# Up-projection's copies, splits and taps ordered over two chunks, and the mixer's tile sums moved to GpSimd

**Profile.** How to read it: one execution, slowest core, us unless ns; L and a number is a source line. 1 busy time by engine, 2 the same in 40 slices (tenths; PEclk the granted TensorE clock), 3 DMA queues, 4 the chain that set the end, 5 groups by cost and what they waited for, 6 DMA issues and landing times. The chain is left out here.

```text
span 1516.6 us, 21813 instructions
## 1 busy us (share of the span) xinstructions
PE 1373.8 (91%) x8208; PEld 676.8 (45%) x8208; DVE 940.8 (62%) x1749; ACT 535.9 (35%) x862; POOL 410.9 (27%) x425
## 2 busy tenths in 40 slices
PE   2799999889999879799998899999999989999986
PEld 1455555545555434244433444444444444444432
DVE  8566666736656748576645776157761577615767
ACT  3312122146656721042214544035440354403422
POOL 6301110134243305124413332014320133201226
PEclk9999999989999988899999999999999999999998
DMA  7101101038567758430003221012210122101202
GB/s 230 42 29 57 29 29 33 11 93 154 114 136 154 146 127 257 168 134 8 8 20 91 62 84 42 1 47 79 84 42 0 49 77 84 43 0 44 81 8 112
DMA packets 183735, 114.05 MB, mean 75 GB/s; under 512 B 83551, under 2 KB 168495, under 8 KB 183367
## 3 DMA queue, kind: packets, MB, share of 16 engines
q1 hardware_dynamic: 183631, 112.65, 28.1%
HBM read 83.77 MB, written 10.15 MB: 62 GB/s over the span
## 5 line engine op out<-in xcount | busy, mean ns | idle before, releaser
L1848 PE MATMUL PS<-all_MT,all_WS 128*128 128x512 f16 x1056 | 246.8, 385 | 29.6 <-ACT ffn_UC L2015 28.2
L1905 PE MATMUL PS<-ffn_WD,ffn_HG 128*128 128x512 f16 x1032 | 225.8, 381 | 4.1 <-POOL ffn_HG L2093 4.1
L1848 PE MATMUL PS<-all_HT,all_WS 128*128 128x512 f16 x792 | 187.1, 382 | 2.8 <-PEq L1415 2.8
L477 PE MATMUL PS<-all_WS,all_HT 128*128 128x512 f16 x768 | 173.6, 383 | 4.8 <-SPq L431 4.8
L1848 PEld LDWEIGHTS PS<-all_MT,all_WS 128*128 128x128 f16 x1056 | 103.1, 100 | 157.4 <-ACT ffn_UC L2015 37.1
L1905 PEld LDWEIGHTS PS<-ffn_WD,ffn_HG 128*128 128x128 f16 x1032 | 101.2, 98 | 127.9 <-POOL ffn_HG L2093 4.5
L838 PE MATMUL PS<-all_WS,all_HT 128*128 128x384 f16 x768 | 134.4, 333 | 2.7 <-SPq L731 2.7
L2093 POOL TENSOR_TENSOR ffn_HG<-ffn_C,ffn_HG 128x1032 f16<-128x1032 f32 x22 | 47.3, 2149 | 292.5 <-ACT ffn_HG L2004 292.5
L2137 DVE SCALAR_TENSOR_TENSOR ffn_C<-ffn_UC,all_CWS,ffn_C 128x512 f32<-128x512 f32 (+1 forms) x88 | 106.8, 1214 | 28.6 <-ACT ffn_C L2048 27.1
L1848 PEld LDWEIGHTS PS<-all_HT,all_WS 128*128 128x128 f16 x792 | 75.9, 98 | 96.0 <-issue 7.4
L477 PEld LDWEIGHTS PS<-all_WS,all_HT 128*128 128x128 f16 x768 | 75.7, 99 | 91.1 <-SPq L431 5.2
(11 more groups left out here) (269 smaller groups left out, 2193.3 us busy)
## 6 DMA issues: line engine op xcount, KB each, us to landing
all_WS<-in_w_down SPq DMA_DIRECT2D x22, 512.0 KB, 3.4
ffn_F<-in_w_up SPq DMA_DIRECT2D x21, 512.0 KB, 4.0
ffn_F<-in_w_up SPq DMA_DIRECT2D x42, 256.0 KB, 4.6
all_STG<-in_w_in SPq DMA_DIRECT2D x32, 256.0 KB, 3.4
all_STG<-in_w_in SPq DMA_DIRECT2D x32, 192.0 KB, 3.2
samples_KC<-in_cache_k_win SPq DMA_DIRECT2D x24, 256.0 KB, 3.6
all_HRES<-in_x_prompt SPq DMA_DIRECT2D x8, 512.0 KB, 7.7
out<-attention_QKV SPq DMA_DIRECT2D x64, 64.0 KB, 1.6
```

The costliest lines, as they stand in the source:

```text
L477: mm = nc.tensor.matmul(Z(p, s)[:n], HT[:, a, k, s * P:s * P + n], WS[:, slot, b, k, :], start=(k == 0 and (a, b) == (0, 0)), stop=(k == K ...
L1848: mm = nc.tensor.matmul(out, UW[:, u, a, s, k], rhs(b, k), start=(start and k == ks[0] and (a, b) == (0, 0)), stop=(stop and k == ks[-1] a ...
L1905: mm = nc.tensor.matmul(db[:, half], HG[:, a, l, t * P:(t + 1) * P], WD[:, b, l, half * 512:(half + 1) * 512], start=(l == 0 and (a, b) == ...
```

**Timings so far.**

| what | before |
|---|---|
| median of 3 executions | 1509.16 us (1508.36 to 1517.0) |
| the profiled execution's own time, and its span | 1518.44 us, 1516.6 us |
| granted TensorE clock, mean | 0.97 |
| busy: TensorE matmul, VectorE, ScalarE, GpSimd | 1373.8 (91%), 940.8 (62%), 535.9 (35%), 410.9 us (27%) |
| first feed-forward product / first down-projection of group 1 | 791.90 us / 927.81 us |
| a chunk in which TensorE never waited (991.54 to 1010.68 us) | 19.14 us |
| the chunk after it (1010.68 to 1031.54 us) | 20.86 us |

**Computes.**

```python
def conv_ffn(h, prefix, w_up, conv_w, conv_b, w_down):
    T = h.shape[1]
    u = h @ w_up                                  # 1024 -> 2 x 2816
    up = jnp.concatenate([prefix.astype(u.dtype), u], axis=1)
    c = conv_b + sum(conv_w[j] * up[:, j:j + T] for j in range(CONV_W))
    a, g = jnp.split(c, 2, axis=-1)
    return (a * jax.nn.gelu(g)) @ w_down, up[:, T:]

def channel_and_embed(h, mix, p, prefix, ln1_g, ln1_b, w_up, conv_w, conv_b, w_down,
                      w_ple_gate, w_ple_proj, ln2_g, ln2_b):
    h1 = layer_norm(ALPHA * h + mix, ln1_g, ln1_b)
    f, conv_state = conv_ffn(h1, prefix, w_up, conv_w, conv_b, w_down)
    e = jax.nn.sigmoid(h1 @ w_ple_gate) * (p @ w_ple_proj)
    return layer_norm(ALPHA * h1 + f + e, ln2_g, ln2_b), conv_state
```

**Patch.** Mixer stage: the sums and differences of the transposed row tiles, from which the feed-forward stage's `TH` is split, were made from PSUM by ScalarE (`save`), VectorE (`diff`) and GpSimd (`diff`); now GpSimd alone makes them, from the f16 high and low parts in SBUF. ScalarE's `t_high` and VectorE's `t_low` move one to two iterations later, and TensorE's transposition no longer waits for `saved` and `t_diff`. GpSimd's power for the next tile (`deviation`) goes ahead of this tile's addition.

Feed-forward stage: on ScalarE the gate half of the convolution's first tap (`tap_g`) of a chunk stands in the next chunk's step, ahead of the first copy; the split of the up weights follows the first copy, that of the weight sums stands between the second and third copy, and that of the down weights between the taps. On VectorE the gate sum, the sample taps and the gate taps of a chunk stand in the next chunk's step. The value taps of the lower half begin before the third partial product is done. The down weights are loaded ahead of the up weights. In the last group three row tiles instead of two start ahead of the last chunk. Cut to its core:

```diff
...
+            RS = SPARE[:, 0, 0:2].rearrange("p s n -> p (s n)")
...
                         pe.wait_ge(h1_ready, BASE + t + 1)
                         if t:
                             pe.wait_ge(lo_ready, BASE + t)
-                            pe.wait_ge(saved, BASE + min(t, HALF))
-                        if t > HALF:
-                            pe.wait_ge(t_diff, BASE + t - HALF)
...
-                    def save(t):
-                        act.wait_ge(wlo, BASE + SAVE_AFTER[t])
-                        act.wait_ge(lo_ready, BASE + t + 1)
-                        nc.scalar.activation(SAVE[t], TB.rearrange("p b n -> p (b n)"), ACT.Copy, scale=S_ACT).then_inc(saved, 1)
-
...
                             high(t + 1)
-                        if t + 1 < HALF:
-                            save(t + 1)
...
-                        if HALF <= t + 1 < NT:
-                            t_high(t + 1)
+                        if HALF < t:
+                            t_high(t - 1)
...
                 def _(pool):
                     count_from_base(pool, 2)
+                    def whole(dst, t):
+                        pool.wait_ge(lo_ready, BASE + t + 1)
+                        return nc.gpsimd.tensor_tensor(dst.rearrange("p (k n) -> p k n", n=P), HT[:, 0, :, t * P:(t + 1) * P],
+                                                       HT[:, 1, :, t * P:(t + 1) * P], ALU.add)
+
+                    def save(t):
+                        pool.wait_ge(wlo, BASE + SAVE_AFTER[t])
+                        whole(SAVE[t], t).then_inc(saved, 1)
+
                     def diff(t):
-                        pool.wait_ge(t_diff, BASE + t - HALF + 1)
-                        nc.gpsimd.tensor_tensor(TF[:, 2], TF[:, 1], SAVE[t - HALF][:, 0:512], ALU.subtract)
-                        nc.gpsimd.tensor_tensor(TF[:, 3], SAVE[t - HALF][:, 512:D], TF[:, 1], ALU.subtract).then_inc(t_ready, 1)
-
-                    pool.wait_ge(ln_in, BASE + 32)
-                    for t in range(NT + 1):
+                        u = t - HALF
+                        if u:
+                            pool.wait_ge(t_lo, BASE + u)
+                        else:
+                            pool.wait_ge(up_taken, BASE + 1)
+                        whole(RS, t).then_inc(t_half, 1)
+                        pool.wait_ge(saved, BASE + HALF)
+                        pool.wait_ge(t_half, BASE + 2 * u + 1)
+                        nc.gpsimd.tensor_tensor(TF[:, 2], RS[:, 512:D], RS[:, 0:512], ALU.subtract).then_inc(t_half, 1)
+                        nc.gpsimd.tensor_tensor(TF[:, 0], RS[:, 0:512], SAVE[u][:, 0:512], ALU.subtract)
+                        pool.wait_ge(t_half, BASE + 2 * u + 2)
+                        nc.gpsimd.tensor_tensor(TF[:, 1], TF[:, 2], SAVE[u][:, 0:512], ALU.add).then_inc(t_diff, 1)
+                        pool.wait_ge(t_diff, BASE + u + 1)
+                        nc.gpsimd.tensor_tensor(TF[:, 3], SAVE[u][:, 512:D], TF[:, 1], ALU.subtract).then_inc(t_ready, 1)
+
+                    def deviation(t):
                         n, u = rows(t), t % 2
                         pool.wait_ge(var_ready, BASE + t + 1)
                         nc.gpsimd.tensor_tensor(RSTD[:n, u:u + 1], VE[:n, u:u + 1], EPSC[:n, 0:1], ALU.pow).then_inc(rstd_ready, 1)
+
+                    pool.wait_ge(ln_in, BASE + 32)
+                    deviation(0)
+                    for t in range(NT + 1):
+                        n, u = rows(t), t % 2
+                        if t < NT:
+                            deviation(t + 1)
                         pool.wait_ge(gained, BASE + t + 1)
                         nc.gpsimd.tensor_tensor(HRES[:n, t], HRES[:n, t], LNP[:n, 1], ALU.add).then_inc(h1_ready, 1)
...
+                        if 0 < t <= HALF:
+                            save(t - 1)
                         if t > HALF:
                             diff(t - 1)
...
-                    def diff(t):
-                        dve.wait_ge(saved, BASE + HALF)
-                        if t > HALF:
-                            dve.wait_ge(t_lo, BASE + t - HALF)
-                        nc.vector.scalar_tensor_tensor(TF[:, 0], TB[:, 0], S_ACT, SAVE[t - HALF][:, 0:512], ALU.mult,
-                                                       ALU.subtract).then_inc(t_half, 1)
-                        dve.wait_ge(t_half, BASE + t - HALF + 1)
-                        nc.vector.scalar_tensor_tensor(TF[:, 1], TB[:, 1], S_ACT, TF[:, 0], ALU.mult, ALU.subtract).then_inc(t_diff, 1)
 
...
-                        if HALF <= t < NT:
-                            t_low(t)
                         if t < NT:
                             low(t + 1)
-                        if HALF <= t + 1 < NT:
-                            diff(t + 1)
...
+                            nc.vector.scalar_tensor_tensor(UW[:, 0, 1, 3:7], US, S_W, UW[:, 0, 0, 3:7], ALU.mult,
+                                                           ALU.subtract).then_inc(up_taken, 1)
...
                         add(t)
+                        if HALF < t:
+                            t_low(t - 1)
...
 
                     def down(g):
                         c, n = GROUPS[g][-1], len(GROUPS[g])
+                        ahead = 3 if g == FINAL else 2
                         pe.wait_ge(lo_ready, c)
                         pe.wait_ge(wd_lo, c)
                         tile_part(0, DB[0], range(n - 1), n)
                         pe.wait_ge(s_done, c)
                         tile_part(1, DB[1], range(n - 1), n)
+                        if ahead == 3:
+                            pe.wait_ge(a_done, c + 1)
+                            pe.wait_ge(s_done, c + 1)
+                            tile_part(2, DB[2], range(n - 1), n)
                         pe.wait_ge(lo_ready, c + 1)
                         pe.wait_ge(wd_lo, c + 1)
-                        for t in range(2):
+                        for t in range(ahead):
                             tile_part(t, DB[t], (n - 1,), n).then_inc(downed, 1)
-                        pe.wait_ge(s_done, c + 1)
-                        tile_part(2, DB[2], range(n), n).then_inc(downed, 1)
+                        if ahead == 2:
+                            tile_part(2, DB[2], range(n), n).then_inc(downed, 1)
 
...
+                    def down_high(c):
+                        act.wait_ge(d_in, 16 * (c + 1))
+                        if group_of(c):
+                            act.wait_ge(parts_done, group_of(c))
+                        nc.scalar.activation(WD[:, 0, c % SLOTS], SDOWN, ACT.Copy, scale=S_W).then_inc(d_hi, 1)
+
+                    def tap_g(c):
+                        ch = slice(c + NCH, c + NCH + 1)
+                        act.wait_ge(c22_done, c + 1)
+                        act.wait_ge(c21_done, c + 1)
+                        if c:
+                            act.wait_ge(prod_ready, c)
+                        nc.scalar.activation(C[:, 1, 0:SEQ], UC3[:, 1:3].rearrange("p s n -> p (s n)"), ACT.Identity, scale=CWS[:, 2, ch],
+                                             bias=CW[:, 3, ch]).then_inc(first_g, 1)
+
+                    def tap_a(c, half):
+                        ch = slice(c, c + 1)
+                        if half:
+                            act.wait_ge(p3, c + 1)
+                            nc.scalar.activation(C[:, 0, HS:SEQ], X(c), ACT.Identity, scale=CWS[:, 2, ch], bias=CW[:, 3, ch]).then_inc(first_a1, 1)
+                            return
+                        act.wait_ge(c11_done, c + 1)
+                        if c:
+                            act.wait_ge(lo_ready, c)
+                        nc.scalar.activation(C[:, 0, 0:HS], UC3[:, 0], ACT.Identity, scale=CWS[:, 2, ch], bias=CW[:, 3, ch]).then_inc(first_a0, 1)
+
+                    def tap_samples(c):
+                        act.wait_ge(s_sum, c + 1)
+                        if c:
+                            act.wait_ge(lo_ready, c)
+                            act.wait_ge(prod_ready, c)
+                        for x in range(2):
+                            ch = slice(c + x * NCH, c + x * NCH + 1)
+                            mm = nc.scalar.activation(C[:, x, SEQ:T], W(c)[:, x * NB:(x + 1) * NB], ACT.Identity, scale=CWS[:, 2, ch],
+                                                      bias=CW[:, 3, ch])
+                        mm.then_inc(s_first, 1)
+
                     def step(c, first, last):
-                        g, ch = group_of(c), slice(c, c + 1)
-                        ch_g = slice(c + NCH, c + NCH + 1)
-                        more = c + 1 < NCH
-                        if more:
-                            up_high(c + 1, False)
+                        if not first:
+                            tap_g(c - 1)
                         act.wait_ge(p1, c + 1)
                         if c:
                             act.wait_ge(a_done, c)
                         nc.scalar.activation(UC3[:, 0], X(c), ACT.Copy).then_inc(snap_a, 1)
-                        if more:
```

(117 more changed lines are left out.)

10 lines of the change are left out of this document (3 added, 7 removed).

**Estimate beforehand.** The prediction took TensorE to bound both changed stages: 1509 us, less 25 won in the feed-forward stage, plus 37 lost in the mixer, gave 1521 us. It took 1520 us, range 1502 to 1534.

**After the run.** The kernel now needs 4.5% more time.

The kernel after the change takes 1581.62 us (1575.44 to 1583.73), the kernel before 1511.6 us in the same comparison: a ratio of 1.0453, 95% interval 1.0407 to 1.0498. It is slower by 4.5%. The profiled execution of after spans 1581.9 us, 65.3 us more than before, with a mean granted TensorE clock of 0.957 (before 0.97).

A forecast was written before the change was run, and what follows sets the result against it.

The forecast's parts named there:

- 37 us lost: Mixer: two late transpositions, 13 + 16 us, and 9 us at the stage's end, less 1.7 of waits removed.
- 25 us won: Feed-forward stage: some 13 us won in the first group, 8 in the others, 4 at the end.
- the 1.5 us for the gate sum and the small operations: Feed-forward loop: gate sum and samples on VectorE take 1.5 us of about 20.3 us a chunk.
- Two waits of 15 us in the mixer: Mixer: GpSimd's sums delay the next addition; TensorE's next transposition starts some 15 us late, twice: 13 + 16 us.
- The end of the mixer: Mixer's end: from the last full tile's product the chain takes 16 us, where 7.2 passed: 9 us lost.
- The start of the mixer: Mixer: only 1.7 us of removed waits counted as gain; late transpositions expected from the second tile on.
- TensorE bounds the feed-forward stage, and its 28.2 us of waits for the first copy can be won: Feed-forward stage: TensorE nearly always busy; putting the copy ahead of ScalarE's split removes its 28.2 us of waits.
- The loop of the new order at 20.3 us: Feed-forward stage: new VectorE and ScalarE loop, about 20.3 us a chunk, against 19.1 for TensorE alone and 20.9 before.
- The strongest other way, that all 45 us of the feed-forward's gaps go: Feed-forward loop hides under TensorE's 19.1 us and GpSimd's sums are quicker than their neighbours: 1496 us; chance of faster 0.07.

The follow-up runs named there:

- the better place: Feed-forward stage as after, mixer as before, GpSimd's weight sums waiting until VectorE has written the down weights' low half: 1527.04 us, one execution, against 1530.6 for the feed-forward change alone.

**Why the prediction was wrong: a loop of VectorE and ScalarE, lengthened by collisions with GpSimd, and a power that waits.**

The prediction was 1520 us, with a range of 1502 to 1534; the kernel takes 1581.62 us, against 1511.6 before. The main cause of the loss is GpSimd's in-order stream in the mixer stage: the mixer change alone took 1563.28 us, 48.6 us more than before. The rest is the feed-forward change, which alone took 1530.62 us, 16.0 us more. The prediction had 37 us lost (its own terms, 13, 16 and 9 less 1.7, make 36) and 25 us won. So it had the direction right, through the mixer, and missed 12 us there; the larger error, 41 us, is the feed-forward stage, where it forecast a gain and a loss came. Two of its terms failed: the 1.5 us for the gate sum and the small operations in the feed-forward stage's loop, which took 5.4 us, and the mixer's start, taken as a small gain, where one power held GpSimd for 20 us.

**Two waits of 15 us in the mixer: right.** The step was that GpSimd's sums of a tile stand ahead of the next tile's addition and wait for a low part that VectorE writes only behind the embedding's addition. TensorE waited 14.96 and 14.44 us there, and the products behind ran at half clock for a while (granted clock 0.50, 12.5 us instead of 10.5). The two tiles became 31 us longer, where 29 were forecast. With the sums one tile later in GpSimd's order, and nothing else changed, the two waits fell to 1.7 us and the kernel with the mixer change alone from 1563.3 to 1535.6 us.

**The end of the mixer: right.** 16 us were expected from the last full tile's product to the next stage, as the same chain of passes has to end there, and 17.5 were measured, where 7.2 had passed before.

**The start of the mixer: overlooked.** The prediction took 1.7 us off for waits that the change removes; the stage became 9.5 us longer up to the seventh tile's transposition. The change also puts the power for tile t+1 (the normalization's reciprocal deviation, on GpSimd) ahead of the addition for tile t, and for the third tile this power waits for statistics that VectorE takes behind the weights' splits and the first tile's low part. GpSimd stood 20 us in it:

```profile
667.94 0.55 POOL L1623 TENSOR_TENSOR mixer_RSTD<-mixer_VE,all_EPSC 128x1 f32<-128x1 f32 x1 [20.10 <-DVE mixer_VE L1670]
668.46 2.34 POOL L1632 TENSOR_TENSOR all_HRES<-all_HRES,mixer_LNP 128x1024 f32<-128x1024 f32 x1
```

The addition that TensorE needed came behind it, 8.6 us late, and half clock cost 2.8 us more. With this one power put behind the addition the wait was gone, the stage 10.1 us shorter and the kernel 8.5 us faster (one execution). The diff showed it: an item moved forward in an in-order stream takes its own wait with it, and the later tiles, where the statistics lie two tiles ahead, hid what the first ones would do.

**"TensorE bounds the feed-forward stage, and its 28.2 us of waits for the first copy can be won": wrong.** TensorE was busy 91% of the span, and most of its waits in the stage named one line, at which it waits for ScalarE's first copy of a partial result; but they were the remainder of a loop of ScalarE and VectorE that took 20.8 to 21.7 us a chunk in the later groups (their first chunk aside), against TensorE's 19.14 (the prediction's 20.9 us is the second chunk of a group; most others took 21.5). In the kernel before, with the copy alone moved ahead of the split, the time did not change (ratio 1.0003, interval 0.9988 to 1.0019), a chunk still took 21.5 us, and the 28.2 us turned into 4.5 us at the first copy, while the waits at the other copies and a sum rose from 5.8 to 30.2 us.

**The loop of the new order at 20.3 us: mis-sized, it is 22.8 us.** The prediction did see that the new order closes a loop through VectorE and ScalarE, and added it up from durations of the kernel before. For one chunk (from the gate sum at 911.11 us on), with the prediction's terms beside it:

| stretch of VectorE's step | predicted us | measured us |
|---|---|---|
| gate sum, 2-wide copy, sample taps | 1.5 | 5.4 |
| down weights' low half | 2.3 | 1.1 |
| gate taps | 2.6 | 2.5 |
| first up split, product | 2.9 | 2.9 |
| ScalarE's high half and split of the sums | 3.0 | 2.9 |
| second up split, two sums | 3.5 | 3.8 |
| first tap on ScalarE, value taps | 4.5 | 4.2 |

All but the first two lines hold. The operations of 8 and 2 columns were priced at the 244 and 161 ns that they had before; in their new place many of them run beside GpSimd's weight sums, and the means become 661 and 686 ns, because one that meets a pass of 1.27 us waits for most of it. The down weights' low half had had such a wait in the kernel before, for GpSimd's 1032-wide pass (2127 ns; it is 1216 without), and lost it. With GpSimd's sums cut to 2 elements and the order left as it is, a chunk took 19.15 us and the kernel with the feed-forward change alone 1476.57 us instead of 1530.62 (one execution). So the new order, free of collisions, fits under TensorE's time, and the collisions turned a gain into a loss. The Trainium skill, "SBUF — State Buffer", section "Who interferes with whom", has this rule, for VectorE instructions with two SBUF inputs and GpSimd's that read SBUF, and the rows here agree with it. The prediction used durations from a place where the neighbour was another one.

**The strongest other way, that all 45 us of the feed-forward's gaps go: closer than it looked, but not in this kernel.** With the sums cut the stage gave 38 us. With all work done and ScalarE's split of the weight sums ahead of the gelu (not between second and third copy), the loop lost its 2.9 us wait for ScalarE, and the feed-forward change took 1484.5 instead of 1530.6 us; with the first chunk left as it was, 1481.8 us, 2.2% less than before (interval 1.9% to 2.5%). The place of this one split in ScalarE's order cost 46 us, more than the gain forecast for the stage.

Not separated: what the third row tile started ahead in the last group brings by itself. The 4.1 us wait that it aims at is gone from the trace, but no run had it alone. Nor does a run separate the earlier load of the down weights and the earlier start of the value taps.

**What to carry to other kernels.**

- The wait of a busy engine names the line at which a loop of other engines catches it, not what the loop costs. Before pricing the removal of a wait, sum the other engines' own round for one step; if that comes to more than the busy engine's step, the wait will come back at the next line (28.2 us at one line here became 4.5, and 24.4 us were added at others). And shorten the loop where it has one engine idle for another (2.9 us a chunk here, worth 46 us in all).
- When VectorE's work is moved, look up what GpSimd does in that stretch, and reprice every operation that has two SBUF inputs: a small one loses about as much as a wide one, most of a GpSimd pass, so many small ones are the worst neighbours. Moving GpSimd's passes beside other operations can merely move the bill (3.6 us gained here).
- In an in-order stream, check each moved wait at the first and last iterations as well as in the middle, and never put work that waits for the current step ahead of work that the next step needs.

**What the runs showed of the hardware that was not expected.**

- A collision of VectorE with GpSimd cost a small operation about as much as a wide one, some 0.8 to 1.1 us beside 512-wide passes of 1.27 us. In the chunk shown, four taps of 8 columns took 3.94 us, where four take 0.9 us without the sums (223 ns each). The 1032-wide product took 1228 ns without the sums, and 2292 ns in the median with the sums put beside it.
- GpSimd loses in the same way: its first 512-wide pass of a chunk took 1270 to 1387 ns in the mean where it met few wide operations and 2209 ns where it was placed beside them. With that and the later start of the sums, the better place won 3.6 us in all (1527.0 against 1530.6 us).
- Behind the waits of 8.6 and 15.0 us on TensorE the granted clock was 0.50 for a while, and the next transpositions and 48 products took 1.97 us instead of 1.04 to 1.09 and 12.4 to 12.5 us instead of 10.5: 2.8 and 2.9 us beyond the wait itself. The waits of 2.0 to 2.2 us before the change had cost 1.7 us (4.45 instead of 2.75 us for twelve products). The length of the wait does not decide it alone: behind 2.93 us, at 876.10 us in the kernel after, twelve products took 2.76 us, and behind 1.71 us, at 913.29 us in the kernel before, as well.
